# Weight tiles in four shared homes, and modulation loads issued ahead of the tiles, in a two-block transformer kernel

## The edit

Four homes now serve both kinds of words: `wHi` and `wLo` get four places each, and the raw tile lies where its rest will lie, so GpSimd subtracts in place. The size of the region stays at eight tiles. Two tiles are still cut ahead (`AHEAD = 2`). A load of tile c+4 now waits until tile c+2 has its high word, which ScalarE writes after TensorE's product with tile c. Where modulation weights and tiles are loaded by turns, the modulation load, with its wait, now stands ahead of the tile's. The bias table of the second block is loaded before tiles 21 and 22 and not after them. At a layer's end both high cuts for the next layer come before the last product's wait, and the last of the four loads waits for that last product.

```diff
-CUTS = 2
+AHEAD = 2
...
-        w_cut = sems("w_cut", CUTS)
+        w_cut = sems("w_cut", RING)
...
-        wring = sb("wring", [P, RING, KT, P])
-        wHi, wLo = (sb(n, [P, CUTS, KT, P], dtype=F32R) for n in ("wHi", "wLo"))
+        at_w = region("w_words", 2 * RING * KT * P, ctx)
+        wring, wLo = at_w("wring", 0, RING, KT, P), at_w("wLo", 0, RING, KT, P, dtype=F32R)
+        wHi = at_w("wHi", RING * KT * P, RING, KT, P, dtype=F32R)
+        turned = [0]
+
+        def home(c):
+
+            return (c + turned[0]) % RING
...
-        def next_loads(sp, first, total=None, slots=range(RING)):
+        def next_loads(sp, first, total=None, last_unit=None, slots=range(RING)):
 
             for j in slots:
                 if total is not None:
-                    old = max(c for c in range(total) if c % RING == j)
-                    sp.wait_ge(w_cut[old % CUTS], old // CUTS + 1)
-                sp.dma_start(wring[:, j, :, :], t["w"][first + j]).then_inc(next_in[min(j, CUTS)], 16)
+                    old = total - RING + j
+                    if old < total - AHEAD:
+                        cut_behind(sp, old)
+                    elif old < total - 1:
+                        sp.wait_ge(w_used, 2 * KT)
+                    else:
+                        sp.wait_ge(*G.is_full(last_unit))
+                sp.dma_start(wring[:, home(j + (total or 0)), :, :], t["w"][first + j]).then_inc(next_in[min(j, AHEAD)], 16)
+
+        def cut_behind(sp, c, i=None):
+
+            until(sp, w_high, c + AHEAD + 1 if i is None else i * RING + (c + AHEAD + 1))
...
             with sp.Fori(0, times) as i:
                 for j in range(RING):
-                    old = c + j - RING
-                    until(sp, w_cut[old % CUTS], i * (RING // CUTS) + (old // CUTS + 1))
-                    load_chunk(sp, w, l, c + j, i * RING + (c + j))
                     if also is not None:
                         also(i, j)
+                    cut_behind(sp, c + j - RING, i)
+                    load_chunk(sp, w, l, c + j, i * RING + (c + j))
...
-            pool.tensor_tensor(wLo[:, c % CUTS, :, :], wring[:, c % RING, :, :], wHi[:, c % CUTS, :, :], ALU.subtract).then_inc(w_cut[c % CUTS], 1)
+            pool.tensor_tensor(wLo[:, home(c), :, :], wring[:, home(c), :, :], wHi[:, home(c), :, :], ALU.subtract).then_inc(w_cut[c % RING], 1)
...
                     for n in range(2 * FT + 2, MODS):
+                        sp.wait_ge(mod_used, n - 1)
+                        sp.dma_start(modw[:, n % 2, :], t["wmod"][l, n]).then_inc(mod_in[n % 2], 16)
                         for _ in range(2):
-                            sp.wait_ge(w_cut[c % CUTS], (c - RING) // CUTS + 1)
+                            cut_behind(sp, c - RING)
                             load_chunk(sp, w, l, c)
                             c += 1
-                        sp.wait_ge(mod_used, n - 1)
-                        sp.dma_start(modw[:, n % 2, :], t["wmod"][l, n]).then_inc(mod_in[n % 2], 16)
...
                     follow_down(act, CH1_DN, g_DN, CH1)
-                    act.wait_ge(w_used, 2 * KT)
-                    next_high(act, 0)
+                    next_high(act, 0, CH1)
+                    next_high(act, 1, CH1)
                     act.wait_ge(*G.is_full(g_DN + KT - 1))
-                    next_high(act, 1)
...
-                    for c in range(2 * RING, 23):
+                    for c in range(2 * RING, 21):
                         chunk(c)
                     for n in (14, 15):
                         sp.wait_ge(*S.is_read(s_ATT + n))
                     sp.dma_start(T_tab[:, :, :], skewed(0)).then_inc(tab_in, 16)
+                    for c in range(21, 23):
+                        chunk(c)
```

More of the change, by code:

```diff
@@ L263, in program @@
         w_full = sems("w_full", RING)
-        w_cut = sems("w_cut", CUTS)
-        next_in, next_cut = sems("next_in", CUTS + 1), sems("next_cut", 2)
+        w_cut = sems("w_cut", RING)
+        next_in, next_cut = sems("next_in", AHEAD + 1), sems("next_cut", 2)
         w_high = sem("w_high")
@@ L386, in next_landed, with next_high @@
+        def cut_behind(sp, c, i=None):
+            until(sp, w_high, c + AHEAD + 1 if i is None else i * RING + (c + AHEAD + 1))
         def next_landed(sp):
-            for s in next_in[:CUTS]:
+            for s in next_in[:AHEAD]:
                 sp.wait_ge(s, 16)
-            sp.wait_ge(next_in[CUTS], 16 * (RING - CUTS))
-        def next_high(act, j):
+            sp.wait_ge(next_in[AHEAD], 16 * (RING - AHEAD))
+        def next_high(act, j, total=0):
             act.wait_ge(next_in[j], 16)
-            act.activation(wHi[:, j, :, :], wring[:, j, :, :], ACT.Copy).then_inc(next_cut[0], 1)
@@ L395, in next_rest @@
[L395 to L399, removed]
+            act.activation(wHi[:, home(j + total), :, :], wring[:, home(j + total), :, :], ACT.Copy).then_inc(next_cut[0], 1)
+        def next_rest(pool, total):
+            for j in range(AHEAD):
+                at = home(j + total)
+                pool.wait_ge(next_cut[0], j + 1)
+                pool.tensor_tensor(wLo[:, at, :, :], wring[:, at, :, :], wHi[:, at, :, :], ALU.subtract).then_inc(next_cut[1], 1)
+            pool.wait_ge(next_cut[1], AHEAD)
@@ L401, in load_chunk @@
         def load_chunk(sp, w, l, c, at=None):
-            sp.dma_start(wring[:, c % RING, :, :], w[l, c if at is None else at]).then_inc(w_full[c % RING], 16)
+            sp.dma_start(wring[:, home(c), :, :], w[l, c if at is None else at]).then_inc(w_full[c % RING], 16)
         def next_chunks(sp, w, l, c, times, also=None):
@@ L408, in next_chunks @@
                 for j in range(RING):
-                    old = c + j - RING
-                    until(sp, w_cut[old % CUTS], i * (RING // CUTS) + (old // CUTS + 1))
-                    load_chunk(sp, w, l, c + j, i * RING + (c + j))
                     if also is not None:
                         also(i, j)
+                    cut_behind(sp, c + j - RING, i)
+                    load_chunk(sp, w, l, c + j, i * RING + (c + j))
         def cut_high(act, c, i=None, Kc=0):
             until(act, w_full[c % RING], 16 * (c // RING + 1) if i is None else i * (16 * Kc // RING) + 16 * (c // RING + 1))
-            act.activation(wHi[:, c % CUTS, :, :], wring[:, c % RING, :, :], ACT.Copy).then_inc(w_high, 1)
+            act.activation(wHi[:, home(c), :, :], wring[:, home(c), :, :], ACT.Copy).then_inc(w_high, 1)
         def follow(act, c, u, i=None, Kc=0, Ku=0):
             until(act, *G.is_full(u, i, Ku))
-            cut_high(act, c + CUTS, i, Kc)
+            cut_high(act, c + AHEAD, i, Kc)
         def follow_down(act, c0, g0, total, behind=None):
-            for c in range(c0, total - CUTS):
+            for c in range(c0, total - AHEAD):
                 j, part = (c - c0) // 3, (c - c0) % 3
@@ L430, in follow_down @@
                     act.wait_ge(w_used, 2 * j + part + 1)
-                    cut_high(act, c + CUTS)
+                    cut_high(act, c + AHEAD)
                 else:
@@ L451, in gemm @@
         def gemm(pe, u, c, rhs, kts, i=None, Ku=0, Kc=0, start=True, stop=True, ready=None, used=True):
-            pe.wait_ge(w_cut[c % CUTS], c // CUTS + 1 if i is None else i * (Kc // CUTS) + (c // CUTS + 1))
+            pe.wait_ge(w_cut[c % RING], c // RING + 1 if i is None else i * (Kc // RING) + (c // RING + 1))
             if start:
@@ L463, in gemm @@
                         pe.wait_ge(*ready(j)[n // 2])
-                    mm = pe.matmul(psG[:, G.slot(u), :], w[:, c % CUTS, k, :], r(j),
+                    mm = pe.matmul(psG[:, G.slot(u), :], w[:, home(c), k, :], r(j),
                                    start=start and j == 0 and n == 0, stop=stop and j == len(kts) - 1 and n == 2)
@@ L693, in _ @@
                     sp.dma_start(xin_sb[:, a, :], t["x"][a * P:(a + 1) * P, :]).then_inc(xin[a], 16)
-                next_loads(sp, 0, slots=range(CUTS))
+                next_loads(sp, 0, slots=range(AHEAD))
                 sp.dma_start(e_in[0:E_ROWS, :], t["e"]).then_inc(pick_in, 16)
@@ L699, in _ @@
                 sp.dma_start(vec2[:, :], t["v2"][0]).then_inc(rope_in, 16)
-                next_loads(sp, 0, slots=range(CUTS, RING))
+                next_loads(sp, 0, slots=range(AHEAD, RING))
                 sp.wait_ge(pro_row, 1)
@@ L750, in _ @@
                 pool.tensor_tensor(wLo[:, 1, 0:3, :], wring[:, 1, 0:3, :], wHi[:, 1, 0:3, :], ALU.subtract).then_inc(next_cut[1], 1)
-                pool.wait_ge(next_cut[1], CUTS)
+                pool.wait_ge(next_cut[1], AHEAD)
             @block.tensor
@@ L793, in _ @@
                     for n in range(2 * FT + 2, MODS):
+                        sp.wait_ge(mod_used, n - 1)
+                        sp.dma_start(modw[:, n % 2, :], t["wmod"][l, n]).then_inc(mod_in[n % 2], 16)
                         for _ in range(2):
-                            sp.wait_ge(w_cut[c % CUTS], (c - RING) // CUTS + 1)
```

(39 more changed lines are left out.)

## What the kernel has to compute

```python
# first block, each layer
h = rms_norm(x, norm_mix_pre[l], NORM_EPS)
x = x + rms_norm(hybrid_mixer(h, ...), norm_mix_post[l], NORM_EPS)
h = rms_norm(x, norm_ffn_pre[l], NORM_EPS)
gu = h @ w_gate_up                      # 1024 -> 2 x 2816
f = (silu(g) * u) @ w_down              # 2816 -> 1024
x = x + rms_norm(f, norm_ffn_post[l], NORM_EPS)

# second block, each layer
mod = silu(c) @ w_mod[l] + b_mod[l]     # 1024 -> 6 x 1024, one row
h = rmsnorm(x, g_mix[l]) * (1 + sc1) + sh1
x = x + gt1 * (mix @ w_out[l])          # four mixers, then w_out
h = rmsnorm(x, g_ffn[l]) * (1 + sc2) + sh2
x = x + gt2 * ((silu(h @ w1[l]) * (h @ w3[l])) @ w2[l])
```

## Baseline

| what | before |
|---|---|
| time, median of 3 | 3144.92 us |
| profiled execution: its own time, its span | 3142.74 us, 3140.9 us |
| TensorE matmuls busy | 3055.5 us, 97% |
| VectorE / ScalarE / GpSimd busy | 1470.6 / 1375.2 / 1343.7 us |
| mean granted TensorE clock | 0.994 |
| high cuts on ScalarE (line 418) | 482 of 1055 ns |
| rests on GpSimd (line 440) | 482 of 2389 ns |
| loads of weight tiles: number, median to landing | 490, 3.2 us |
| loads of modulation weights: number, median to landing | 96, 5.4 us |
| DMA rate over the span, rate in 590 to 830 us | 106 GB/s, 192 GB/s |

### Profiler output for the unedited kernel

The page is one execution under the profiler, slowest core; times in us unless marked ns, Lnnn a source line. Parts: engine busy times, 40 slices in busy tenths (PEclk is TensorE's granted clock), DMA queues, the critical chain, the costliest instruction groups (busy, mean ns, idle before and its releaser), DMA issues. The chain is left out here.

```text
span 3140.9 us, 45316 instructions
## 1 busy us (share of the span) xinstructions
PE 3055.5 (97%) x15912; PEld 2554.7 (81%) x15912; DVE 1470.6 (47%) x2604; ACT 1375.2 (44%) x2111; POOL 1343.7 (43%) x685
## 2 busy tenths in 40 slices
PE   8999999999999999999999999999999999999999
PEld 7788888788887788888788886777888867778887
DVE  5754336555525743346555424953222149532221
ACT  7865554322227866563322224564222245642222
POOL 3233333444453233334444453544444445444444
PEclk9999999999999999999999999999999999999999
DMA  3122222355522122222365523212323322122332
GB/s 146 60 84 91 90 84 86 105 210 199 195 94 90 61 83 87 90 90 94 114 212 193 189 84 114 75 34 81 100 100 107 106 105 74 36 80 101 101 106 93
DMA packets 93595, 333.28 MB, mean 106 GB/s; under 512 B 10864, under 2 KB 12080, under 8 KB 93232
## 3 DMA queue, kind: packets, MB, share of 16 engines
q1 hardware_dynamic: 91760, 325.52, 29.9%
q10 hardware_dynamic: 1728, 6.36, 0.5%
HBM read 329.69 MB, written 8.44 MB: 108 GB/s over the span
## 5 line engine op out<-in xcount | busy, mean ns | idle before, releaser
L440 POOL TENSOR_TENSOR wLo<-wring,wHi 128x1024 fp32r<-128x1024 f32 x482 | 1151.6, 2389 | 1604.3 <-ACT wHi L418 1604.1
L464 PE MATMUL psG<-hHi,wHi 128*128 128x512 f32 x2992 | 1156.4, 386 | 10.9 <-ACT whole L1929 3.7
L464 PE MATMUL psG<-hLo,wHi 128*128 128x512 f32 x2992 | 1144.2, 382 | 20.1 <-POOL hLo L505 16.7
L464 PE MATMUL psG<-hHi,wLo 128*128 128x512 f32 x2992 | 1138.5, 381 | 0.0
L418 ACT ACTIVATE wHi<-wring 128x1024 fp32r<-128x1024 f32 x482 | 508.3, 1055 | 894.9 <-PE psG L464 879.1
L464 PEld LDWEIGHTS psG<-hLo,wHi 128*128 128x128 f32 x2992 | 567.8, 190 | 120.4 <-POOL hLo L505 34.0
L464 PEld LDWEIGHTS psG<-hHi,wHi 128*128 128x128 f32 x2992 | 568.5, 190 | 115.4 <-issue 33.7
L464 PEld LDWEIGHTS psG<-hHi,wLo 128*128 128x128 f32 x2992 | 569.0, 190 | 76.3 <-issue 0.5
L464 PE MATMUL psG<-hidHi,wHi 128*128 128x512 f32 x704 | 267.9, 380 | 0.0
L464 PE MATMUL psG<-hidLo,wHi 128*128 128x512 f32 x704 | 267.0, 379 | 0.0
L464 PE MATMUL psG<-hidHi,wLo 128*128 128x512 f32 x704 | 267.0, 379 | 0.0
(11 more groups left out here) (332 smaller groups left out, 3423.2 us busy)
## 6 DMA issues: line engine op xcount, KB each, us to landing
wring<-in_w SPq DMA_DIRECT2D x490, 512.0 KB, 3.2
modw<-in_wmod SPq DMA_DIRECT2D x96, 512.0 KB, 5.4
e_copies<-e_rows ACTq DMA_DIRECT2D x8, 512.0 KB
T_tab<-e_copies SPq DMA_DIRECT2D x4, 1024.0 KB, 5.9
mask<-in_mask SPq DMA_DIRECT2D x2, 1536.0 KB, 6.0
xin_sb<-in_x SPq DMA_DIRECT2D x4, 512.0 KB, 4.7
e_copies<-e_rows ACTq DMA_DIRECT2D x8, 256.0 KB
out<-o_sb SPq DMA_DIRECT2D x4, 512.0 KB, 3.4
```

What stands on the lines that cost most here:

```text
L440: pool.tensor_tensor(wLo[:, c % CUTS, :, :], wring[:, c % RING, :, :], wHi[:, c % CUTS, :, :], ALU.subtract).then_inc(w_cut[c % CUTS], 1)
L464: mm = pe.matmul(psG[:, G.slot(u), :], w[:, c % CUTS, k, :], r(j), start=start and j == 0 and n == 0, stop=stop and j == len(kts) - 1 and ...
```

## Forecast, written ahead of the run

The prediction took TensorE to bound the first block's gate/up products, 10.36 us a pair. Stalls of 22 x 3.0 = 66 us, with layers' ends within 2 us, gave 3212 us, range 3190 to 3238.

## On the chip

Change in run time: +3.0%.

| | before | changed |
|---|---|---|
| median | 3144.82 us (3142.53 to 3145.89, 4 runs) | 3239.59 us (3227.33 to 3247.93, 4 runs) |
| ratio, 95% interval | | 1.0296 [1.0270, 1.0323] |
| profiled execution: own time, span | 3142.74, 3140.9 us | 3227.33, 3225.4 us |
| mean granted TensorE clock in the profiled execution | 0.994 | 0.991 |

The kernel became 95 us slower, and its time now differs by 20 us from one execution to the next, where it differed by 3. The profiled execution of the changed kernel is the fastest of its four; the 84.5 us by which its span is longer are accounted for first.

A forecast was written before the change was run, and what follows sets the result against it.

The forecast's parts named there:

- That the homes alone cost nothing: First block's gate/up products: a tile's load starts about 1.1 us after a product, wanted 10.4 us later; no cost.
- The size of a stall: First block's gate/up pairs: tile ready at about 706.9, TensorE wants it at 703.95, a stall of 3.0 us.
- How often: First block's gate/up stage: every second pair stalls, 11 in each of two layers, 22 x 3.0 = 66 us.
- The layers' ends: Layers' ends: one high cut of 1.06 us leaves ScalarE's tail, the last load starts later; sum within 2 us.
- The clock: TensorE behind a stall: granted clock may be lower for some microseconds, adding to the stall; no size given.
- The other side: Gate/up stage: queues of TensorE, ScalarE and GpSimd hide the late loads; only cuts gone from tails count, 3142 us.

## Afterwards

### Why the prediction was right, and where it was not

**The main cause of the slowdown is the order of two loads in SyncE's program.** In the gate/up loop of the first block the modulation load, which waits for a modulation product of VectorE, was put ahead of the weight tile's load, so the tile inherited the wait. Put back in the loop alone, with all else of the change kept, the kernel took 3145.40 us against 3144.06 (ratio 1.0005 [0.9995, 1.0014]); the order alone, done in the kernel before, took 3228.37 us against 3144.38. The whole change measures 3239.59 us against 3144.82.

*That the homes alone cost nothing.* Forecast: with the four homes a tile's load waits for TensorE's product, starts 1.1 us after it and is wanted 10.4 us later. Right for the tiles, as the 1.0005 shows. It was not complete: with the tile's load put ahead again both in the loop and behind it, where the down products begin, the kernel took 3164.92 us. The last modulation load then stood behind tiles that wait for TensorE, VectorE waited 6.43 us for it, and TensorE 5.9 us in each layer for VectorE; about 13 us more went with a lower granted clock (mean 0.990 against 0.994), whose cause was not tested. The order that harms the loop is the order that the homes need behind it.

*The size of a stall.* Forecast: the tile's load waits for a modulation product that ends 4.6 us after a gate/up pair; with 0.7 us of issue, 4.4 us of load, 1.05 us of high cut on ScalarE and 2.36 us of rest on GpSimd the tile comes 3.0 us too late for TensorE. Measured: 30.7 us in 10 waits in the first layer and 30.1 us in 10 in the second. In one of them ScalarE's high cut waits for the landing (3.84 us idle), the rest follows, and TensorE's product waits for the rest (3.02 us idle). Right.

*How often.* Forecast: every second pair, 11 in each of two layers, 66 us. Measured: TensorE's waits for rests rose from 2.6 to 69.3 us, 66.7 us more. Right, and not only in the sum: ten stalls lie in each gate/up stage and an eleventh, of 2.9 and 3.0 us, just behind it.

*The layers' ends.* Forecast: a high cut less in ScalarE's tail and a later last load, together within 2 us. The kernel with the order put back in the loop has the new ends and is 1.3 us off in all, inside its interval; its three stretches from the end of one gate/up stage to the next, each with a layer's end in it, are 715.9, 420.6 and 408.0 us against 715.7, 419.0 and 408.9. Right, as a sum.

*The clock.* This is the step that failed. TensorE's clock fell behind some of the stalls. The prediction said that a stall "may also lower TensorE's granted clock for some microseconds, which would add to it", and gave it no term; the predicted 3212 us are the waits alone. Measured: 12 us of full-speed work lost in the first layer's stage of the profiled execution (mean clock 0.90 over 100 us and 0.98 over the next), none in the second, and the stage 260.7 against 250.5 us with equal waits. The four executions had mean clocks of 0.991, 0.987, 0.985 and 0.984 at spans of 3225.4, 3239.8, 3235.8 and 3245.9 us, against 0.994 before. One minus the clock, times the span, estimates the full-speed time lost: 19 us before, 29 us in the fastest of the four, 42 to 52 us in the others. So the clock took some 10 us more than before in the profiled execution and 23 to 33 in the others. The rest of the added span is 65 to 76 us. In the profiled execution it is 74: 66.7 us of it are the waits for rests, 3.2 us are longer waits for the rests of the activations (19.9 against 16.7), and some 4 us are not assigned. The median, 28 us above the forecast of 3212 and 1.6 us above the upper end of the range, lies there mainly for the clock. Lengthening each gate/up pair with unused matmuls kept the clock full and the runs within 2 to 3 us of each other, at 3284 us and, with half as many, 3241 us; these kernels have costs of their own and do not price the clock. The Trainium skill, TensorE: Matmul & The Clock Gate, What's actually happening, says that the gate sets the clock by how busy the array has been recently, between 1.2 and 2.4 GHz. The traces agree: before a stall of 3.02 us the matmuls start 0.215 us apart, and 1.4 us after it they start 0.43 us apart. Which stalls are followed by the lower clock differs between two layers with equal waits, and what decides that was not tested.

*The other side*, that the queues of the engines would hide the late loads (3142 us), did not happen: the high cuts themselves waited for landings, 154.1 us in 60 places against 8.6 in 2.

### What to carry to other kernels

A wait in the program that issues the loads holds back every load behind it. Before a load with a wait is moved ahead of another, write down when the other is wanted and what then releases it; here a wait that ends 4.6 us after a pair, plus 0.7 + 4.4 + 1.05 + 2.36 us and some 0.2 us between the steps, missed a deadline of 10.4 us by 3.0. And count an idle gap in TensorE twice, once as itself and once for the clock behind it, with a range on the upper side: here the waits were forecast within 1 us, and the clock added an estimated 10 to 33.

### What the runs showed that was not expected

VectorE's modulation product, 128 x 1024 with both inputs in SBUF, takes 1.23 us, and 3.22 us when a GpSimd rest (2.36 us alone, two inputs in SBUF) is under way: in one place it ended 1.1 us after that rest. The spread of its durations in the changed kernel (ns, min/median/max):

```profile
L1542 DVE CUSTOM_DVE_ANT_0 modw<-modw,cb x96: 1224/1354/3318, 604.6 to 1853.7; 128x1024 f32<-128x1024 f32 x96
```

Its mean rose from 1341 to 1776 ns with the change. In the one stalled pair of the changed kernel that was followed this cost nothing: the high cut of the tile whose load the slow product released waited 3.64 us for TensorE, and not for the landing. The other way round a rest took 2.60 us, when it began 0.4 us before the end of a modulation product. Even a copy of 128 x 4 float32 took 2.11 us beside a rest in one kernel, and 0.17 us in others where no rest was under way. The Trainium skill, SBUF — State Buffer, Who interferes with whom, describes an exclusive lock on a port pair that VectorE and GpSimd share, also for a VectorE instruction with two inputs in SBUF against a GpSimd instruction that reads SBUF. The traces agree: where the rest began 0.33 us ahead, 2.03 us of its 2.36 were left, and with 1.23 us that makes 3.26; the product took 3.23. In the kernel before the two engines seldom meet (median 1254 ns, mean 1341). So the distance between them is part of the tuning, and a shift of a few microseconds in one load can undo it. With the tile's load put ahead again for the first tile of each pair only, the kernel was 52 us slower than before, where 0 to 15 were expected, and its trace has such collisions in the chain that releases the late tiles; how much of the 52 us they are was not tested.
